# A hybrid encoder block on eight cores: how the setup loads its weights, masks and constants

### What is the reference?

```python
mod = jax.nn.silu(c) @ w_ada + b_ada                 # w_ada: 1024 x 3072
shift, scale, gate = jnp.split(mod, 3, axis=-1)
h = _rmsnorm(x, norm_g) * (1.0 + scale[:, None, :]) + shift[:, None, :]
p = h @ w_in                                         # w_in: 1024 x 8224
(q, k, v, z_gla, ra_f, ra_b, u, vs, z_gmlp, m_gla, m_gmlp) = _split_cols(p, IN_SPLITS)
log_a_f = jnp.maximum(jax.nn.log_sigmoid(ra_f @ alpha_fw_w + alpha_fw_b) / GLA_TAU, LOG_DECAY_FLOOR)
log_a_b = ...                                        # ra_f, ra_b: 16 columns each of w_in
o_fw = _gla_chunked(qh, kh, vh, laf, strict=False)   # masks inside chunks of 64
o_bw = flip(_gla_chunked(flip(qh), flip(kh), flip(vh), flip(lab), strict=True))
o = o_fw + o_bw
o = o * lax.rsqrt(jnp.mean(o * o, axis=-1, keepdims=True) + EPS) * gla_norm_g[None, :, None, :]
y_gla = (o * jax.nn.silu(z_gla)) @ w_br_gla
vs = _layernorm(jax.nn.gelu(vs), gmlp_ln_g, gmlp_ln_b)
y_gmlp = (jax.nn.gelu(u) * spatial_gate(vs) * jax.nn.silu(z_gmlp)) @ w_br_gmlp
merged = jax.nn.sigmoid(m_gla) * y_gla + jax.nn.sigmoid(m_gmlp) * y_gmlp
return _rmsnorm(x + gate * (merged @ w_out), final_g)
```

### What was edited?

The low-rank columns come as an input of their own, `w_ra` (128 x 256, laid out on the host, each partition's 256 numbers contiguous), in one load, and VectorE copies them into the three blocks of `Wra` in bf16. The scan mask `mask65` is made by two memsets on GpSimd. The mask of the attention is loaded and kept for one head (128 x 128), and the predicated copy reads it broadcast over four heads. `w_ada` has eight slots (over `Wv`, `Wzm`, `Wqk`, `Wst`), so its eight loads are issued without a wait; the first tile of `x` is issued behind the sixth chunk, and the other constants behind all eight. The large weights whose slots are shared wait for the `w_ada` products that read them.

```diff
--- before.py
+++ after.py
@@ -45,6 +45,7 @@
     w_ada = din("w_ada", [D, 3 * D])
     b_ada = din("b_ada", [1, 3 * D])
     w_in = din("w_in", [D, IN_W])
+    w_ra = din("w_ra", [128, 8 * 32])
     A4_d = [din("alpha4" + dn, [98, 512]) for dn in "fb"]
     gngT_d = din("gla_norm_gT", [128, 8])
     lngT_d = din("gmlp_ln_gT", [128, 8])
@@ -56,8 +57,7 @@
     w_out = din("w_out", [D, D])
     fin_g = din("final_g", [1, D])
     ident_d = din("c_ident", [128, 128])
-    mskb_d = din("c_maskb", [128, 512])
-    scan_d = din("c_scan", [1, 1040])
+    mskb_d = din("c_maskb", [128, 128])
     lo_d = din("c_lorow", [98, 1])
     i2_d = din("c_i2", [2, 2])
 
@@ -104,7 +104,7 @@
 
         Wvs, Wu, Wv, Wzm, Wqk, Wst = [sb(top, "W%d" % i, [128, 8, 1024], BF16) for i in range(6)]
         ident = sb(top, "ident", [128, 128], BF16)
-        mskb = sb(top, "mskb", [128, 512], I32)
+        mskb = sb(top, "mskb", [128, 128], I32)
         egf = sb(top, "egf", [128, NST, 16], F32)
         gngT = sb(top, "gngT", [128, 8], F32)
 
@@ -124,7 +124,8 @@
         (ld_c, ld_a4, ld_id, ld_wra, ld_wvs, ld_wu, ld_wv, ld_wzm, ld_wqk, ld_wk, ld_sc, sc_rdy, wa_mm, m_row, m_t, m_tr, b_rs,
          b_in, b_wsb, b_bb, m_alpha, m_msk) = sems("", "ld_c ld_a4 ld_id ld_wra ld_wvs ld_wu ld_wv ld_wzm ld_wqk ld_wk ld_sc sc_rdy "
                                                   "wa_mm m_row m_t m_tr b_rs b_in b_wsb b_bb m_alpha m_msk")
-        wa_ld = [sem("wa_ld%d" % i) for i in range(4)]
+        m_wra = sem("m_wra")
+        wa_ld = [sem("wa_ld%d" % i) for i in range(8)]
         x_ld = [sem("x_ld%d" % i) for i in range(2)]
 
         def st1(q):
@@ -168,12 +169,13 @@
         lnbT = sb(top, "lnbT", [128, 8], F32)
         lorow = sb(top, "lorow", [98, 1], F32)
         i2 = sb(top, "i2", [2, 2], F32)
-        wa = [flat(w).bitcast(F32)[:, k * 2 * D:(k + 1) * 2 * D] for w in (Wst, Wqk) for k in range(2)]
+        wa = [flat(w).bitcast(F32)[:, k * 2 * D:(k + 1) * 2 * D] for w in (Wv, Wzm, Wqk, Wst) for k in range(2)]
         mod = flat(gu)[0:2, :]
         bada2 = flat(qk).bitcast(F32)[0:2, :]
         A4 = [flat(prodT).bitcast(F32)[0:98, dn * 512:(dn + 1) * 512] for dn in range(2)]
         ws32 = T[:].rearrange("p (a b) -> p a b", a=8)
-        msk32 = flat(ktok).bitcast(F32)
+        msk32 = flat(ktok).bitcast(F32)[:, 0:128]
+        ra32 = flat(vb[0]).bitcast(F32)[:, 0:256].rearrange("p (a b) -> p a b", a=8)
         ones32 = Sb[0][:].bitcast(F32)[:, 0:128]
 
         (p_ra, p_vs, p_kt, p_zf, p_zb, p_kv, p_u, p_v, p_zm, p_h, p_sg, p_q, p_k, p_gt) = sems(
@@ -287,18 +289,17 @@
         def sp_setup(e):
             e.dma_start(out=scT[:], in_=cT[:, :, :]).then_inc(ld_sc, 16)
             for kc in range(8):
-                if kc >= 4:
-                    e.wait_ge(wa_mm, kc - 3)
-                e.dma_start(out=wa[kc % 4], in_=w_ada[kc * 128:(kc + 1) * 128, 0:2 * D]).then_inc(wa_ld[kc % 4], 16)
-                if kc == 3:
+                e.dma_start(out=wa[kc], in_=w_ada[kc * 128:(kc + 1) * 128, 0:2 * D]).then_inc(wa_ld[kc], 16)
+                if kc == 5:
                     for k in range(2):
                         e.dma_start(out=xt[k], in_=xrows(st1(0)[1], k)).then_inc(x_ld[k], 16)
-                    e.dma_start(out=bada2, in_=b_ada[0:1, 0:2 * D].broadcast_to([2, 2 * D])).then_inc(ld_c, 16)
-                    e.dma_start(out=ngT[:], in_=ngT_d[:, :]).then_inc(ld_c, 16)
-                    e.dma_start(out=i2[:], in_=i2_d[:, :]).then_inc(ld_c, 16)
-                    for dn in range(2):
-                        e.dma_start(out=A4[dn], in_=A4_d[dn][:, :]).then_inc(ld_a4, 16)
-                    e.dma_start(out=lorow[:], in_=lo_d[:, :]).then_inc(ld_a4, 16)
+            e.dma_start(out=bada2, in_=b_ada[0:1, 0:2 * D].broadcast_to([2, 2 * D])).then_inc(ld_c, 16)
+            e.dma_start(out=ngT[:], in_=ngT_d[:, :]).then_inc(ld_c, 16)
+            e.dma_start(out=i2[:], in_=i2_d[:, :]).then_inc(ld_c, 16)
+            e.dma_start(out=ra32.rearrange("p a b -> p (a b)"), in_=w_ra[:, :]).then_inc(ld_wra, 16)
+            for dn in range(2):
+                e.dma_start(out=A4[dn], in_=A4_d[dn][:, :]).then_inc(ld_a4, 16)
+            e.dma_start(out=lorow[:], in_=lo_d[:, :]).then_inc(ld_a4, 16)
             e.dma_start(out=ws32, in_=wsT_d[:, :, :]).then_inc(b_in, 16)
             e.dma_start(out=flat(BB), in_=bs_d[0:1, :].broadcast_to([128, D])).then_inc(b_in, 16)
             e.dma_start(out=lnbT[:], in_=lnbT_d[:, :]).then_inc(b_in, 16)
@@ -440,12 +441,11 @@
 
         def pool_setup(e):
             e.dma_start(out=ident[:], in_=ident_d[:, :]).then_inc(ld_id, 16)
-            e.dma_start(out=mask65[:], in_=scan_d[0:1, :].broadcast_to([128, 1040])).then_inc(ld_id, 16)
-            for blk in range(3):
-                e.dma_start(out=Wra[:, :, 32 * blk:32 * blk + 32],
-                            in_=w_in_v[:, :, C_RAF:C_RAF + 32]).then_inc(ld_wra, 16)
             e.memset(RA4[96:98, :], -1.0).then_inc(g_init, 1)
             e.wait_ge(g_init, 1)
+            own_p.mark(e.memset(mask65[:], 1.0))
+            e.wait_ge(own_p.sem, own_p.n)
+            own_p.mark(e.memset(mask65[:].rearrange("p (m t) -> p m t", t=65)[:, :, 0:1], 0.0))
             for dn in range(2):
                 e.memset(flat(L[dn]), 0.0).then_inc(g_init, 1)
             e.memset(ones32, 1.0).then_inc(g_init, 1)
@@ -453,11 +453,15 @@
             e.memset(sel[:, 1:3], 0.0).then_inc(g_init, 1)
             e.memset(sel[:, 0:1], 1.0).then_inc(g_init, 1)
             e.memset(sel[:, 3:4], 1.0).then_inc(g_init, 1)
-            e.wait_ge(wa_ld[2], 32)
+            e.wait_ge(wa_ld[6], 16)
             for w, c0, s in ((Wvs, C_VS, ld_wvs), (Wu, C_U, ld_wu), (Wv, C_V, ld_wv), (Wzm, C_ZM, ld_wzm),
                              (Wqk, C_Q, ld_wqk)):
+                if w is Wv:
+                    e.wait_ge(wa_mm, 2)
+                if w is Wzm:
+                    e.wait_ge(wa_mm, 4)
                 if w is Wqk:
-                    e.wait_ge(wa_mm, 8)
+                    e.wait_ge(wa_mm, 6)
                     for n in range(2):
                         e.dma_start(out=w[:, :, H[n]], in_=w_in_v[:, :, c0 + n * 512:c0 + (n + 1) * 512]
                                     ).then_inc((s, ld_wk)[n], 16)
@@ -478,9 +482,9 @@
         def pe_setup(e):
             e.wait_ge(sc_rdy, 1)
             for kc in range(8):
-                e.wait_ge(wa_ld[kc % 4], 16 * (kc // 4 + 1))
+                e.wait_ge(wa_ld[kc], 16)
                 for n in range(4):
-                    ins = e.matmul(P[n // 2][0:2, H[n % 2]], lhsT=scT[:, kc, :], rhs=wa[kc % 4][:, n * 512:(n + 1) * 512],
+                    ins = e.matmul(P[n // 2][0:2, H[n % 2]], lhsT=scT[:, kc, :], rhs=wa[kc][:, n * 512:(n + 1) * 512],
                                    start=(kc == 0), stop=(kc == 7), skip_group_check=True)
                 ins.then_inc(wa_mm, 1)
 
@@ -554,14 +558,14 @@
                                        rhs=wsT[:, 4 * n + g4, :], start=True, stop=True)
                 ins.then_inc(p_sg, 1)
 
-            e.wait_ge(ld_id, 32)
+            e.wait_ge(ld_id, 16)
             trans_h(0)
             pe_mod(e)
             for s in range(NST):
                 h, q = hT[s % 2], s - 1
                 if s < NST:
                     if s == 0:
-                        e.wait_ge(ld_wra, 48)
+                        e.wait_ge(m_wra, 3)
                     else:
                         e.wait_ge(a_v, 2 * s)
                     e.wait_ge(d_h, s + 1)
@@ -1054,6 +1058,10 @@
                                        scalar=lorow[96:98, 0:1], in1=A4[dn][96:98, :], op0=ALU.mult,
                                        op1=ALU.subtract).then_inc(m_alpha, 1)
 
+            e.wait_ge(ld_wra, 16)
+            for blk in range(3):
+                e.tensor_copy(out=Wra[:, :, 32 * blk:32 * blk + 32], in_=ra32).then_inc(m_wra, 1)
+
         def dve_mod(e):
             e.wait_ge(ld_c, 48)
             e.wait_ge(wa_mm, 8)
@@ -1189,6 +1197,7 @@
                 e.tensor_tensor(out=prodT[:, n, :], in0=G[n][:], in1=gu[:, n, :], op=ALU.mult).then_inc(d_sg, 1)
 
             norm_x(0)
+            e.wait_ge(own_p.sem, 2)
             dve_mod(e)
             h_evac(0)
             for s in range(NST + 1):
@@ -1258,7 +1267,9 @@
         def dve_phase2(e):
             def copy_b(s, k):
                 e.wait_ge(b_A, 2 * s + k + 1)
-                e.copy_predicated(out=A[k][:], mask=mskb[:], data=P[(a, c)[k]][:, 512:1024]).then_inc(v_cp, 1)
+                e.copy_predicated(out=A[k][:].rearrange("p (m t) -> p m t", t=128),
+                                  mask=mskb[:].unsqueeze(1).broadcast_to([128, 4, 128]),
+                                  data=P[(a, c)[k]][:, 512:1024].rearrange("p (m t) -> p m t", t=128)).then_inc(v_cp, 1)
 
             def scale_T(s, k):
 
@@ -1394,13 +1405,11 @@
 
 def _consts():
     t = np.arange(128)
-    scan = np.ones((1, 16, 65), np.float32)
-    scan[:, :, 0] = 0.0
```

(5 more changed lines are left out.)

### What did one profiled run look like?

How to read it: one execution, slowest core, us unless ns; L and a number is a source line. 1 busy time by engine, 2 the same in 40 slices (tenths; PEclk the granted TensorE clock), 3 DMA queues, 4 the chain that set the end, 5 groups by cost and what they waited for, 6 DMA issues and landing times.

```text
span 1546.6 us, 29843 instructions; the slowest of 8 cores (1542.7 to 1546.6 us)
## 1 busy us (share of the span) xinstructions
PE 1448.6 (94%) x11387; PEld 1070.5 (69%) x11468; DVE 948.8 (61%) x1392; ACT 822.1 (53%) x1205; POOL 32.6 (2%) x63
## 2 busy tenths in 40 slices
PE   5649999999999999999889999999999999999996
PEld 0327777777777677777577777877778877788774
DVE  1136898898988788887634465444554445544454
ACT  1145676777777677766434544445444454444541
POOL 1100000000000000000000000000000000000000
PEclk9789999999999999999999999999999999999998
DMA  9994556555555432217962333223342233322211
GB/s 268 185 169 104 150 146 177 164 148 152 166 170 151 130 117 110 110 69 227 323 200 81 112 137 121 99 83 103 136 139 94 86 106 137 137 83 87 99 56 55
DMA packets 63853, 208.16 MB, mean 135 GB/s; under 512 B 10134, under 2 KB 12182, under 8 KB 57822
## 3 DMA queue, kind: packets, MB, share of 16 engines
q1 hardware_dynamic: 48304, 184.77, 34.9%
q0 software_dynamic: 15408, 21.47, 10.0%
HBM read 158.99 MB, written 79.18 MB: 154 GB/s over the span
## 4 chain that ended last, share of the span: by engine, by line
PE 61%; DVE 19%; issue 7%; DMA 5%; ACT 5%; another core or an unknown queue 1%; DVEq 1%; ACTq 0%; POOL 0%; SPq 0%; POOLq 0%
PE ps L663 29%; PE ps L656 14%; PE ps L530 10%; PE ps L523 3%; DVE G L1179 3%; DMA W<-w_in 3%; DVE hT L1163 2%; DVE T L1086 2%; DMA W<-w_ada 2%; DVE qk L1103 2%; DVE Cb L1113 1%; DVE Cf L1113 1%; DVE tmm L1313 1%; DMA s_sb<-Sb 1%
## 5 line engine op out<-in xcount | busy, mean ns | idle before, releaser
L530 PE MATMUL ps<-hT,W 128*128 128x256 bf16 x3072 | 349.8, 273 | 15.3 <-DMA W<-w_in 9.3
L530 PEld LDWEIGHTS ps<-hT,W 128*128 128x128 bf16 x3072 | 298.9, 98 | 64.0 <-issue 22.5
L523 PE MATMUL ps<-W,hT 128*128 128x512 bf16 x976 | 225.0, 384 | 25.2 <-DMA W<-w_in 21.1
L663 PE MATMUL ps<-hT,W 128*128 128x256 bf16 x2048 | 230.3, 273 | 2.0 <-DVE wsT L1305 1.7
L663 PEld LDWEIGHTS ps<-hT,W 128*128 128x128 bf16 x2048 | 200.3, 98 | 29.3 <-issue 3.2
L523 PEld LDWEIGHTS ps<-W,hT 128*128 128x128 bf16 x1024 | 99.2, 99 | 136.7 <-issue 32.6
L1349 DVE SCALAR_TENSOR_TENSOR qk<-qk,ps 128x1024 f32<-128x1024 f32 x32 | 39.1, 1221 | 246.9 <-PE ps L663 246.9
L656 PE MATMUL ps<-W,vb 128*128 128x512 bf16 x496 | 113.8, 383 | 9.2 <-DVE T L1282 5.9
L656 PE MATMUL ps<-W,hT 128*128 128x512 bf16 x495 | 113.9, 383 | 7.7 <-DVE tmm L1313 6.4
L663 PE MATMUL ps<-Cf,W 128*128 128x256 bf16 x1024 | 114.4, 273 | 0.0
L663 PEld LDWEIGHTS ps<-Cf,W 128*128 128x128 bf16 x1024 | 100.2, 98 | 11.6
(11 more groups left out here) (168 smaller groups left out, 2234.7 us busy)
## 6 DMA issues: line engine op xcount, KB each, us to landing
xt<-x SPq DMA_DIRECT2D x32, 512.0 KB, 5.8
s_qk<-qk SPq DMA_DIRECT2D x16, 1024.0 KB, 4.9
xt<-s_qk SPq DMA_DIRECT2D x16, 1024.0 KB, 5.7
W<-s_wst SPq DMA_DIRECT2D x6, 2048.0 KB, 14.9
W<-w_ada SPq DMA_DIRECT2D x8, 1024.0 KB, 16.9
W<-w_in POOLq DMA_DIRECT2D x4, 2048.0 KB, 49.2
s_hts<-hT SPq DMA_DIRECT2D x16, 512.0 KB, 3.1
s_v<-vb SPq DMA_DIRECT2D x16, 512.0 KB, 2.6
```

Source lines behind the costliest of these rows:

```text
L523: ins = e.matmul(P[pr][:, H[n]], lhsT=h[:, kc, k * 128:(k + 1) * 128], rhs=W[:, kc, H[n]], start=(kc == 0), stop=(kc == 7))
L530: ins = e.matmul(P[pr][:, m * ST:(m + 1) * ST], lhsT=W[:, kc, c0 + m * 128:c0 + (m + 1) * 128], rhs=h[:, kc, :], start=(kc == 0), stop=(kc ...
L663: ins = e.matmul(P[pr][:, m * ST:(m + 1) * ST], lhsT=W[:, kc, c0 + m * 128:c0 + (m + 1) * 128], rhs=h[:, kc, :], start=(kc == 0), stop=(kc ...
```

### How fast was the old version?

| what | value |
|---|---|
| time, median of 3 | 1548.87 us (1547.79 to 1551.06) |
| the profiled execution: its time | 1548.11 us |
| the profiled execution: span of the slowest core | 1546.6 us (all cores 1542.7 to 1546.6) |
| PE busy | 1448.6 us (94%) |
| DVE / ACT / POOL busy | 948.8 / 822.1 / 32.6 us |
| bytes moved by DMA | 208.16 MB, mean 135 GB/s |
| DMA queue q1 (hardware) / q0 (software, GpSimd's) | 34.9% / 10.0% of 16 engines' span |

### What did the forecast say?

Full DMA engines were taken to bound the start until the fourth weight matrix lands; 6.9 us for small packets and 1.1 us for bytes made about 8 us, 1548.9 - 8 = 1541, forecast 1540.8 us, range 1534.5 to 1546.0.

### What happened to the run time?

The kernel now needs 0.59% less time.

The changed kernel takes 1541.58 us (median; 1550.65 us for the kernel before beside it), a ratio of 0.9941 with a 95% interval of 0.9928 to 0.9954: 9.1 us faster, 7.1 to 11.2 us. In a second round of runs, on chip 14, the same pair gave 0.9950 (0.9938 to 0.9962), 7.7 us. The forecast was 1540.8 us, faster. All ratios leave out the executions in which the cores of one die ran longer at a lower clock (one of the changed kernel's six).

What follows compares the result with a forecast made beforehand.

Steps and rivals of the forecast that it cites:

- What bounds the setup: Start of the kernel: DMA engines full until the fourth weight matrix lands, TensorE waiting 12.24 us for the third, 8.09 for the fourth.
- The main cause: Transfers queued before the fourth weight matrix: taking away low-rank and mask loads makes it land earlier, together about 8 us.
- The order is worth nothing: Eight slots and constants behind w_ada only reorder: weight loads start perhaps 10 us sooner but share engines with those constants.
- The price of the small packets: Low-rank weight loads in the setup: 3,072 packets of 128 bytes at 36 ns of one engine, about 6.9 us removed.
- The masks: Mask loads in the setup: 260 KB and 192 KB go, 128 KB low-rank weights come; 0.32 MB less, about 1.1 us.
- The other side: Predicated copy with broadcast mask: 32 copies of 683 ns, if twice as long, cost 22 us, giving 1563 us; chance 4%.

### Why was the prediction right, and which terms of it were off?

**What bounds the setup: right.** The prediction said that the sixteen DMA engines are full until the fourth weight matrix has landed, and that the end moves with that landing. On core 0 the DMA share is 0.96 or more in each of 14 stretches from 9 to 113 us, in both kernels, and TensorE waits for a transfer before the third and the fourth matrix on every core. The nine traced executions show that the end follows: the start on the fourth matrix (mean of the eight cores) moves over 11.9 us, and what is left of the same execution behind it stays within 2.8 us.

| traced execution | its time, us | start on the fourth matrix | time less start |
|---|---|---|---|
| kernel before | 1548.11 | 113.2 | 1434.9 |
| changed kernel | 1541.09 | 106.0 | 1435.1 |
| only the contiguous low-rank load (chip 3) | 1546.61 | 109.7 | 1436.9 |
| only the eight slots and the order (chip 3) | 1553.59 | 115.9 | 1437.7 |
| changed, with the strided loads back (chip 3) | 1548.92 | 111.7 | 1437.2 |
| only the masks (chip 3) | 1549.11 | 112.0 | 1437.1 |
| changed, with the old order (chip 14) | 1542.62 | 106.0 | 1436.6 |
| before, with 3,072 more small packets (chip 14) | 1553.83 | 117.8 | 1436.0 |
| changed kernel (chip 14) | 1541.77 | 106.0 | 1435.7 |

The start of one traced execution is not the typical one of its kernel, though. With the order alone it came 2.7 us later than in the kernel before, for a kernel that was as fast (ratio 0.9998), and with the masks alone only 1.2 us earlier, for one that was 2.9 us faster. What a part of the change is worth is therefore taken from the timed runs.

**The main cause: transfers taken away ahead of the weights.** The contiguous low-rank load alone gave 3.6 us (ratio 0.9977), the masks alone 2.9 us (0.9981), and both together, with the old order kept, gave 0.9952, 7.4 us of the changed kernel's 7.7 us (0.9950) on the same chip. Masks and low-rank load are thus the whole gain as far as it can be measured, and they add up within their intervals (3.6 + 2.9 = 6.5 us). With the strided loads put back into the changed kernel 4.2 us of the gain were left (0.9973).

**The order is worth nothing: right in its size, wrong in its picture.** The prediction said that eight slots and late constants would start the weight loads about 10 us sooner, and that this would gain nothing since they then share the engines with the constants. The loads did start 9.7 us sooner (41.7 to 32.0 us, means of the cores), but little of it by the order: the order alone left them at 41.8 us, and with both other parts made and the old order kept they started at 34.3 us. The kernel with both other parts and the old order was as fast as the one with the new (0.9952 against 0.9950), and used the fourth matrix at 105.99 against 106.03 us, though its first four weight loads were issued 2.3 us later and the halves of the fifth matrix 8.9 us later (means of the cores). A worth of up to some 2 us either way would not have shown. The Trainium skill's page "DMA: Bandwidth & Descriptors", section "Rules for kernel authors", has it that transfers issued from different engines all run on the same 16 DMA engines and interleave. This case's traces agree: with the three strided loads put back on GpSimd's queue in the changed kernel, the seventh w_ada chunk of SyncE's queue let the weight loads go at 39.5 us instead of 32.0 us.

**The price of the small packets: one and a half to nearly two times too high.** The prediction took 3,072 packets of 128 bytes at 36 ns of one engine each, the queue's busy time over its packets, for 6.9 us, and with the 128 KB put in their place some 6.5 us net. Measured were 3.6 us when they went from the kernel before, and 4.7 us when as many more were put in (1.9 to 5.3 and 2.6 to 6.8 us). Their bytes alone do not explain it either: 0.39 MB less 0.13 MB are 1.0 us at 270 GB/s, and the 0.39 MB put in are 1.5 us, both below the intervals. The step that failed is the one from a packet's busy time to time lost. Busy times of several queues overlap on an engine: on core 2 of the kernel before the two queues' shares add up to 101.4% from 2 to 60 us (35.8% and 65.6%), and to 106.8% from 50 to 110 us:

```profile
DMA packets 4932, 10.08 MB, mean 168 GB/s; under 512 B 166, under 2 KB 685, under 8 KB 4929
...
q0 software_dynamic: 4482, 8.42, 99.0%
q1 hardware_dynamic: 447, 1.62, 7.8%
```

And with 2,031 packets fewer on the software queue each core moved 11.21 MB in its first 41 us against 10.98 MB. Beside the 0.13 MB that the missing packets had written themselves, that is 0.36 MB more, where the freed busy time would have bought 1.2 MB. A part of the small packets' busy time therefore cost nothing. That it was hidden behind the large packets is what the shares suggest; no run shows it by itself. By the added packets one cost 4.7 us x 16 / 3072 = 24 ns of an engine, by the removed ones (3.6 us + 0.5 us for the load put in their place) x 16 / 3072 = 21 ns. The Trainium skill's page "DMA: Bandwidth & Descriptors", section "Specifications", gives 512 B as the least transfer for line rate. The runs agree for the one small size they have: 128 bytes in 24 ns are 5.3 GB/s of an engine, where 270 GB/s over 16 engines are 17 GB/s.

**The masks: 0.45 MB counted, 0.73 MB no longer read.** The prediction counted 260 KB for the scan mask and 192 KB for the attention mask, 0.45 MB or 1.6 us at the 290 GB/s that it used (the first 41 us of the kernel before show 270 GB/s, which changes this by 0.1 us). But the scan mask was a load that casts, and 260 KB is what it writes; it reads 532 KB of float32. HBM reads fell by 0.73 MB with the masks alone, 2.7 us at 270 GB/s, and 2.9 us were measured (1.4 to 4.5). The interval holds 1.6 us as well, so the time does not decide between the two sizes. The weights do: their loads cast too, and in the lines above the software queue, busy 99.0% of the 60 us, wrote 8.42 MB. That is 140 GB/s as written and 281 GB/s as read, and the second is near the 270 GB/s of the float32 loads. The size to count for a casting load here is that of its source. No run took the scan mask alone, so its share of the 2.9 us, and whether its place ahead of everything matters, is not shown.

**The two errors offset each other.** 6.5 + 1.6 = 8.1 us were forecast net of the replacing load, 3.6 + 2.9 = 6.5 us measured part by part, and 7.7 to 9.1 us for the whole in two rounds of runs. The forecast also subtracted its 8 us from 1548.9 us, where the kernel before took 1550.65 us beside the changed one. That the forecast time missed by 0.8 us only is therefore partly luck.

**The other side: did not come.** The feared cost was the predicated copy reading its mask broadcast over four heads, 22 us if each of the 32 copies took twice as long. It took 683 ns as before, and the longest waiter on it lost 1.8 us in all against 1.6 us.

**Open.** Whether the first round's 9.1 us and the parts' sum of 6.5 us differ in truth: the intervals (7.1 to 11.2 us, and about 4.2 to 8.8 us for the sum) overlap, and the second round gave 7.7 us. The two parts were measured alone on chip 3 and together on chip 14, so that a gain which only the two together bring is neither shown nor excluded.

### What carries over to other kernels?

Where the start of a kernel is bound by full DMA engines, look for what can be taken off the queues ahead of the last needed load. The order among those transfers moved waits around here and left the end where it was, within some 2 us. Price the removal of large packets by the bytes read from HBM (a casting load by its source). Small packets cost more than their bytes and less than their busy time: here about 0.6 to 0.7 of it. Constants that a memset on an idle engine can make, and copies of a mask that a broadcast read can replace, are worth a try: the two together gave 2.9 us for 0.73 MB.

### What did the runs show of the hardware that was not expected?

- The w_ada products ended at 39.1 us instead of 50.9 us (means of the cores), 12 us sooner, and nothing came of it: TensorE then waited 4.79 us for VectorE, which in turn had waited until 38.03 us for the last of the constants that now stand behind w_ada, and the first weight was there just afterwards. In the order of the trace after, core 0:

```profile
44.06 1.86 PE L549 MATMUL ps<-ident,xn 128*128 128x128 bf16 x16 [4.79 <-DVE xn L1160]
...
59.34 5.35 PE L527 MATMUL ps<-W,hT 128*128 128x512 bf16 x16 [0.85 <-DMA W<-w_in]
```

- On core 0 TensorE's granted clock from 44 to 60 us was 0.50 after, the lower of its two levels (1.2 of 2.4 GHz), behind the 4.79 us in which it had waited; before, it was 0.96 or more from 39 to 56 us and 0.50 from 56 to 68 us. The 16 transposes at 44.06 us took 1.86 us after, and the 16 of the next tile 1.06 us. Both kernels have such stretches: the 64 products of the second matrix, which take 7.15 us later on, took 9.18 us after and 9.66 us before on this core. The kernel lost no time that shows by it, since TensorE then waited 9.59 us for the third matrix all the same.
- Small packets on the software queue held up the hardware queue beside them by as much as they cost the kernel, or more. Without them, and with nothing else changed, the weight loads go at 37.6 us instead of 41.7 us, 4.0 us sooner, for 3.6 us gained. With the three strided loads put back in the changed kernel, the seventh w_ada chunk let the weight loads go at 39.5 us instead of 32.0 us (means of the cores), 7.5 us later; the kernel as a whole lost 3.6 to 5.0 us by it.
